# A streaming-encoder trunk on eight cores: x loaded turned, keys projected first, the FoX bias in zero rows, and the output product begun between attention steps

## The chip, the cores and the metric

The kernel runs on all 8 cores of one Trainium2 chip. Each core computes its own 32 of the 256 output rows and receives no data from the others. The metric is the device time of the slowest core, in microseconds (us); lower is better. A core has TensorE (matmul), VectorE, ScalarE, GpSimd and SyncE, which work in their own order and meet at semaphores. In the profile they are PE (and PEld, its weight loads), DVE, ACT, POOL and SP.

## The reference

Two layers, each a mixer and an expert channel mixer (PEER), with a residual around each. This document is about the mixer of layer 0 and what follows it:

```python
h = rmsnorm(x, norm_mix[0])
proj = h @ w_in                       # qa, ka, va, fa (gates), qd, kd, vd
log_f = log_sigmoid(fa + f_bias); cum = cumsum(log_f)
# FoX: 8 heads of 64, causal
logits = qa @ ka.T * scale + (cum[q] - cum[k]);  out_a = softmax(logits) @ va
# diff: 4 heads, two maps each, chunk-causal, rotary on 16 of 64 columns
out_b = (softmax(q1 @ k1.T * scale) - lam * softmax(q2 @ k2.T * scale)) @ vd
out_b = rmsnorm(out_b, subln) * (1 - lam_init)
x = x + concat([out_a, out_b]) @ w_out
# PEER: 8 heads choose 16 of 16384 experts per row by top-k of query-key scores
x = x + sum_k gate_k * gelu(u[e_k] . h2) * v[e_k],  h2 = rmsnorm(x, norm_ffn[0])
```

Inputs are fp32: x (256, 1024), weights (1024, n), and per layer 16,384 expert rows u and v of 1,024 each.

## The kernel before

**Work and tiles.** A core orders the 256 tokens so that its own are in row tile 0 of 128 rows. Queries need row tile 0 alone; keys and values need both. The weights of layer 0's mixer come in eight blocks of 1024 x 512 (2,048 KB each): QD, KD, VD (diff), QF, KF, VF (FoX) and two halves of the output weight. An fp32 product is made of three products in a rounded type: each block is split into a high part by ScalarE (L608, `w_hi`) and a low part by VectorE (L894, `w_lo`), in four quarters, and TensorE adds high x high (L1247), low rows x high (L1254) and high rows x low (L1262 or L1259). One row tile of a block is 24 such matmuls.

**Order.** A hand-written list, `FIRST`, is walked by TensorE, ScalarE and VectorE, each of which does its part of every item: ("split", m, q) is quarter q of block m, ("in", b, tt) the projection, ("begin", ...) its first half, ("T", b, tt) the turn of rows into columns, ("step", k) one attention step. A step k makes the logits and the softmax of head pair k, turns the probabilities of pair k - 2 and multiplies those of pair k - 3 by the values. Pairs 0 to 3 are diff, 4 to 7 FoX. At k = 7 VectorE also makes the inverse root of the four diff heads (L851 to L856) and their gains (L992), which gives `mix_ready`. ("mixT", half) turns the mixed rows.

```python
FIRST += split(6, 2) + [("begin", VF, 1), ("step", 6)] + split(6, 3) + [("in", VF, 1), ("step", 7), ("step", 8)] + split(7, 0)
FIRST += [("begin out", 0), ("step", 9), ("begin out", 1), ("step", 10), ("mixT", 0), ("mixT", 1)] + split(7, 1, 2, 3)
```

TensorE's results of the items "in", "T", "f", "cum", "mixT" and "out" go in turn through three PSUM banks (`JOBS`, `bank_of`); a bank is used again once ScalarE has copied its last content (`mm_out`). FoX's bias is a product of its own: `station` x `moving` (L1337), made by `gate_operands` (L941, L944), before q x k (L1339).

**Loads.** SyncE issues the loads in one order and waits before each block until the block that held its place was used:

```python
BEFORE[BLOCK["pq", 0, 3]] = BLOCK["out", 0, 0]
...
                elif BEFORE[n] is not None:
                    sp.wait_ge(mm_done, LAST_USE[BEFORE[n]] + 1)
```

Blocks 2 and 3 of layer 0's PEER queries ("pq") take the places of output half 0, two blocks of layer 1 those of half 1.

**PEER.** After the output product x is turned again, queries and scores are made, and VectorE routes (L1005 to L1077). For each of 128 picks GpSimd gathers one u and v row for each of 128 partitions, 1,024 KB, into one of 7 slots (L577); VectorE makes the dot product (L1095), ScalarE the gate (L738 to L742), TensorE adds v (L1452), which frees the slot. Layer 1 has 32 picks.

## Time and profile before

| | |
|---|---|
| median of 3 runs | 712.11 us (708.91 to 712.17) |
| the profiled execution | 708.56 us, its slowest core's span 706.4 us |
| spans of the other cores | 696.4 to 705.1 us |
| PE, DVE, ACT, POOL busy | 476.5, 379.0, 257.2, 178.2 us |
| DMA | 218.32 MB, mean 309 GB/s |
| first gather of layer 0 | at 128.66 us |

Rows of a timeline read: start, duration (both us; of several instructions from the first's start to the last's end), engine, line, operation, output <- inputs, shape, count, and in brackets how long the engine rested before and what ended the rest. A window's DMA share is the mean busy share of the core's 16 DMA engines. Durations of matmuls overlap: the distance from start to start tells the pace. An fp32 matmul is shown as two instructions.

### The profile page before, as it was taken

The numbers are of one execution on the slowest core, as the hardware profiler recorded it, in microseconds if no ns is written. First come the engines' busy times: TensorE is split into PE (matmuls) and PEld (weight loads), VectorE is DVE, ScalarE is ACT, GpSimd is POOL, SyncE is SP. The second block draws the span as 40 slices with busy tenths as digits, with TensorE's granted clock in tenths as the row PEclk, the third lists the DMA queues.
The fourth block names the chain that finished last, engine by engine and source line by source line (L and its number), as shares of the span: only waits on it lengthen the run. The fifth ranks groups of instructions, "written<-read, shape, count | busy, mean of one in ns | idle before, by whom it ended". The sixth has DMA issues, their size and how long they took to land.

```text
span 706.4 us, 6162 instructions; the slowest of 8 cores (696.4 to 706.4 us)
## 1 busy us (share of the span) xinstructions
PE 476.5 (67%) x1885; PEld 249.0 (35%) x1885; DVE 379.0 (54%) x965; ACT 257.2 (36%) x710; POOL 178.2 (25%) x172
## 2 busy tenths in 40 slices
PE   4999999988647757567486397486666786433332
PEld 3787777964213222122132142132222543200000
DVE  5567655844474473564654734834434218848444
ACT  5466653143243332342242333332233232524222
POOL 1000000413214324324243243153320002352520
PEclk9999999999979979979989889899999998555555
DMA  9984756999999999999999999999998997999993
GB/s 269 305 294 149 219 169 188 319 328 343 339 341 324 337 332 320 346 337 331 340 338 340 343 330 348 335 329 343 340 342 303 308 356 251 315 343 344 341 334 148
DMA packets 28064, 218.32 MB, mean 309 GB/s; under 512 B 3200, under 2 KB 3584, under 8 KB 4480
## 3 DMA queue, kind: packets, MB, share of 16 engines
...
q10 hardware_dynamic: 96, 0.07, 0.0%
HBM read 217.79 MB, written 0.13 MB: 308 GB/s over the span
## 4 chain that ended last, share of the span: by engine, by line
DMA 49%; PE 23%; DVE 11%; issue 8%; ACT 7%; POOL 1%; SPq 0%; POOLq 0%; ACTq 0%; DVEq 0%
DMA slots<-uv,route 43%; PE ps_lg L1452 9%; DMA ring<-w 5%; PE ps_mm L1247 2%; PE ps_mm L1254 1%; PE ps_mm L1262 1%; ACT L738 1%; PE ps_mm L1405 1%; ACT diag L742 1%; PE ps_mm L1394 1%; DVE product L1095 1%; PE ps_lg L1339 1%; ACT gates L739 1%; POOL slots L577 1%; DMA slots<-x 1%
## 5 line engine op out<-in xcount | busy, mean ns | idle before, releaser
L1452 PE MATMUL ps_lg<-slots,diag 128*128 128x512 f32 x512 | 258.5, 644 | 133.0 <-ACT diag L742 132.8
L1095 DVE SCALAR_TENSOR_TENSOR product<-slots,h_rows 128x1024 bf16<-128x1024 f32 x160 | 194.2, 1225 | 233.9 <-DMA slots<-uv,route 233.9
L577 POOL DMA_INDIRECT slots<-uv,route x160 | 172.9, 1081 | 445.5 <-PE ps_lg L1452 256.7
L1452 PEld LDWEIGHTS ps_lg<-slots,diag 128*128 128x128 f32 x512 | 96.4, 202 | 293.7 <-ACT diag L742 208.0
L738 ACT ACTIVATE gates<-dots 128x1 f32<-128x1 f32 x160 | 32.0, 200 | 257.2 <-DVE product L1095 257.0
L1447 PE MATMUL ps_lg<-slots,diag 128*32 128x256 f32 x256 | 32.6, 619 | 61.5 <-ACT diag L742 60.0
L742 ACT ACTIVATE diag<-cf,gates 128x128 f32<-128x128 f32 (+1 forms) x160 | 61.7, 385 | 5.2
L894 DVE TENSOR_TENSOR w_lo<-ring,w_hi 128x1024 fp32r<-128x1024 f32 x32 | 37.7, 1221 | 23.5 <-ACT w_hi L608 23.5
L739 ACT ACTIVATE gates<-gates,route 128x1 f32<-128x1 f32 x160 | 47.1, 294 | 5.2
L608 ACT ACTIVATE w_hi<-ring 128x1024 fp32r<-128x1024 f32 x32 | 32.0, 1051 | 16.1 <-DMA ring<-w 16.1
L1447 PEld LDWEIGHTS ps_lg<-slots,diag 128*32 128x32 f32 x256 | 6.9, 139 | 87.6 <-ACT diag L742 85.1
L1247 PE MATMUL ps_mm<-w_hi,h_hi 128*128 128x512 f32 x80 | 34.1, 426 | 3.8 <-ACT w_hi L608 3.6
L1254 PE MATMUL ps_mm<-w_hi,h_lo 128*128 128x512 f32 x80 | 32.8, 410 | 0.0
L738 ACT ACT_TABLE_LOAD x10 | 12.8, 1283 | 31.7 <-DVE product L1095 31.7
L881 DVE TENSOR_TENSOR h_t<-ps_lg,cf 128x512 f32<-128x512 f32 x10 | 6.9, 691 | 27.6 <-PE ps_lg L1223 27.3
L1262 PE MATMUL ps_mm<-w_lo,h_hi 128*128 128x512 f32 x80 | 20.4, 389 | 0.0
L1247 PEld LDWEIGHTS ps_mm<-w_hi,h_hi 128*128 128x128 f32 x80 | 16.1, 201 | 8.3 <-issue 4.4
L1254 PEld LDWEIGHTS ps_mm<-w_hi,h_lo 128*128 128x128 f32 x80 | 16.1, 201 | 3.0
L1394 PE MATMUL ps_mm<-h_t,ring 128*128 128x128 f32 x128 | 15.4, 276 | 1.2 <-issue 1.2
L1262 PEld LDWEIGHTS ps_mm<-w_lo,h_hi 128*128 128x128 f32 x80 | 15.0, 188 | 3.2
L1394 PEld LDWEIGHTS ps_mm<-h_t,ring 128*128 128x128 f32 x128 | 14.8, 192 | 1.4 <-issue 1.4
L678 ACT ACTIVATE slots<-ps_lg,neg_max 128x256 f32<-128x256 f32 x16 | 7.5, 471 | 16.2 <-DVE neg_max L963 16.2
...
## 6 DMA issues: line engine op xcount, KB each, us to landing
...
route<-masks SPq DMA_DIRECT2D x1, 640.0 KB, 20.7
```

Of the source, the lines that this page charges most:

```text
L577: pool.indirect_dma_start(out=slots[:, s * 2 * D:(s + 1) * 2 * D], out_offset=None, in_=uv[l], in_offset=bass.IndirectOffsetOnAxis(ap=idx[ ...
L738: link(act.activation(gates[:, k:k + 1], dots[:, k:k + 1], ACT.Gelu_apprx_tanh))
L739: link(act.activation(gates[:, k:k + 1], gates[:, k:k + 1], ACT.Copy, scale=weight[:, k:k + 1]))
L742: act.activation(diag[:, i % DIAGS, 0:width], spread, ACT.Copy, scale=gates[:, k:k + 1]).then_inc(diag_ready, 1)
L894: dve.tensor_tensor(lo, raw, hi.bitcast(F32), ALU.subtract).then_inc(w_lo_ready, 1)
L1095: dve.scalar_tensor_tensor(out=product[:, k % 2, :], in0=slot(i)[0], scalar=1.0, in1=h_rows[:], op0=ALU.mult, op1=ALU.mult, accum_out=dots ...
L1247: pe.matmul(bank, rows_hi[:, c], hi[:, c], start=(c == 0 and not begun), stop=False)
L1254: pe.matmul(bank, rows_lo[:, c], hi[:, c], start=False, stop=False)
L1262: ins = pe.matmul(bank, rows_hi[:, c], lo[:, c], start=False, stop=(c == C - 1))
L1394: ins = pe.matmul(bank[:, b * P:(b + 1) * P], w[:, c, at:at + P], h_t[:, c, 0:P], start=(c == 0), stop=(c == C - 1))
L1447: ins = pe.matmul(ps_lg[j * OWN:(j + 1) * OWN, 0, 0:PART], diag[:, i % DIAGS, 0:OWN], slot(i)[1][:, j * PART:(j + 1) * PART], start=(k == ...
L1452: ins = pe.matmul(ps_lg[:, half, :], diag[:, i % DIAGS, :], slot(i)[1][:, half * COLS:(half + 1) * COLS], start=(k == 0), stop=(k == PICKS ...
```

## The change

- x comes a second time, turned (`x_t`, 1,024 KB), straight into `h_t`, whose layout changes to row tile, chunk, row. TensorE's turns of x go; VectorE multiplies by the gain in place. x itself is loaded behind the first block.
- The blocks' order is KD, VD, QD, QF, KF, VF. Rotary is done for each row tile by itself. The gates are made with 32 columns in four column strips (`w_f` is 128 KB, it was 512) and folded by a turn ("fT").
- FoX's keys are kept apart (`k_fox`), one copy for each of a pair's two heads, with the bias rows in the 64 partitions that were zero; `q_pad` likewise. The station products go.
- FoX's probabilities are normalized by VectorE before they are turned; the value product has the values as the stationary side, so its result is already turned. ScalarE copies it to `mix_hi`, VectorE makes `mix_lo`. Only the diff heads are turned ("mixT").
- The output product is cut in pieces between steps 8, 9 and 10 (`out_chunks`). x is not added by a matmul; VectorE adds it (`add_out`), where ScalarE copied.

```diff
+KD, VD, QD, QF, KF, VF = range(6)
 RING = 3
...
-FIRST = split(0) + [("root",)] + split(1) + [("in", QD, 0)] + split(2) + [("in", KD, 0), ("in", KD, 1)] + split(3)
-FIRST += [("f",), ("in", VD, 0), ("in", VD, 1)] + split(4) + [("in", QF, 0), ("cum",), ("T", QD, 0), ("T", KD, 0), ("T", KD, 1)]
+FIRST = [("squares",), ("root",), ("in", KD, 0)] + split(1) + [("rope", KD, 0), ("in", KD, 1), ("rope", KD, 1), ("f",)]
+FIRST += [("in", VD, 0), ("fT",), ("abs",)] + split(2) + [("lam",), ("logs",), ("in", VD, 1), ("T", KD, 0), ("T", KD, 1)] + split(3)
+FIRST += [("in", QD, 0), ("rope", QD, 0), ("log",)] + split(4) + [("in", QF, 0), ("cum",), ("T", QD, 0)]
 FIRST += [("begin", KF, 0), ("step", 0)] + split(5, 0) + [("in", KF, 0), ("step", 1)] + split(5, 1)
 FIRST += [("T", QF, 0), ("begin", KF, 1), ("step", 2), ("T", KF, 0)] + split(5, 2) + [("in", KF, 1), ("step", 3)] + split(5, 3)
 FIRST += [("begin", VF, 0), ("T", KF, 1), ("step", 4)] + split(6, 0, 1) + [("in", VF, 0), ("step", 5)]
-FIRST += split(6, 2) + [("begin", VF, 1), ("step", 6)] + split(6, 3) + [("in", VF, 1), ("step", 7), ("step", 8)] + split(7, 0)
-FIRST += [("begin out", 0), ("step", 9), ("begin out", 1), ("step", 10), ("mixT", 0), ("mixT", 1)] + split(7, 1, 2, 3)
+FIRST += split(6, 2) + [("begin", VF, 1), ("step", 6)] + split(6, 3) + [("in", VF, 1), ("step", 7)] + split(7, 0) + [("step", 8)]
+FIRST += [("mixT",)] + split(7, 1) + [("outs", 0, 0, 4), ("step", 9)] + split(7, 2) + [("outs", 1, 0, 4), ("outs", 0, 4, 7)]
+FIRST += [("step", 10)] + split(7, 3) + [("outs", 1, 4, 7), ("outs", 0, 7, 8), ("outs", 1, 7, 8)]
...
             sp.dma_start(cf[:], consts).then_inc(consts_in, 16)
-            sp.dma_start(xo[:], x[0:P, :]).then_inc(x_in[0], 16)
-            sp.dma_start(x_rest, x[P:T, :]).then_inc(x_in[1], 16)
...
+            def load_turned(tt):
+                sp.dma_start(h_t[:, tt].rearrange("p c t -> p (c t)"), x_t[tt]).then_inc(x_t_in[tt], 16)
...
                 half = C * COLS // 2 if n in HALVED else 0
                 if half:
+                    load_turned(0)
                     sp.dma_start(block_place(n)[:, 0:half], w[n][:, 0:half]).then_inc(w_half, 16)
+                    load_turned(1)
                 sp.dma_start(block_place(n)[:, half:], w[n][:, half:]).then_inc(w_full[PLACE[n]], 16)
-            for n in range(2):
-                load_block(n)
+            load_block(0)
+            sp.dma_start(xo[:], x[0:P, :]).then_inc(x_in[0], 16)
+            sp.dma_start(x_rest, x[P:T, :]).then_inc(x_in[1], 16)
+            load_block(1)
...
-                    copy(k_t[:, pairs, tt * P:(tt + 1) * P], bank).then_inc(mm_out, 1)
+                    if b == KD:
+                        copy(k_t[:, :, tt * P:(tt + 1) * P], bank).then_inc(mm_out, 1)
+                        return
+                    copy(k_fox[0:HD, :, 0, tt * P:(tt + 1) * P], bank[0:HD])
+                    copy(k_fox[HD:P, :, 1, tt * P:(tt + 1) * P], bank[HD:P]).then_inc(mm_out, 1)
...
+                u = k - LEAD - 1
+                if DIFF_HEADS <= u < PAIRS:
+                    act.wait_ge(pv_done, u + 1)
+                    copy(mix_hi[:, u, :], ps_pv[:, u % 4 * P:(u % 4 + 1) * P]).then_inc(mix_hi_ready, 1)
...
+                bank = ps_mm[:, J["mixT",] % BANKS, :]
+                dve.tensor_tensor(mix_lo[:, 0:4, :], bank.rearrange("p (c t) -> p c t", c=4), mix_hi[:, 0:4, :].bitcast(F32),
                                   ALU.subtract).then_inc(mix_lo_ready, 1)
+            def add_out(half):
+                dve.wait_ge(mm_done, J["out", 0, half] + 1)
+                to = xo[:, half * COLS:(half + 1) * COLS]
+                dve.tensor_tensor(to, to, ps_mm[:, J["out", 0, half] % BANKS, :], ALU.add).then_inc(mm_out, 1)
...
             def gate_operands():
                 dve.wait_ge(mm_out, J["cum",] + 1)
-                dve.tensor_scalar(moving, cum, cf[:, CF["mv_scale"]], cf[:, CF["mv_add"]], ALU.mult, ALU.add)
-                for h in range(FOX_HEADS):
-                    scale, add = (cf[:, CF[name].start + h:CF[name].start + h + 1] for name in ("st_scale", "st_add"))
-                    ins = dve.tensor_scalar(station[:, h, :], cum[:, 0:P], scale, add, ALU.mult, ALU.add)
+                for m in range(2):
+                    rows = slice(HD * (1 - m), HD * (2 - m))
+                    both = cum[rows].unsqueeze(1).to_broadcast([HD, PAIRS - DIFF_HEADS, T])
+                    dve.tensor_scalar(k_fox[rows, :, m, :], both, cf[rows, CF["mv_scale"]], cf[rows, CF["mv_add"]], ALU.mult, ALU.add)
+                    for p in range(PAIRS - DIFF_HEADS):
+                        scale, add = (cf[rows, CF[name].start + 2 * p + m:CF[name].start + 2 * p + m + 1] for name in ("st_scale", "st_add"))
+                        ins = dve.tensor_scalar(q_pad[rows, DIFF_HEADS + p, m, :], cum[rows, 0:P], scale, add, ALU.mult, ALU.add)
                 ins.then_inc(bias_ready, 1)
...
+                    else:
+                        e = ex[:, u % 3, :].rearrange("p (m k) -> p m k", m=2)
+                        dve.tensor_tensor(e, e, rden[:, u, :].unsqueeze(2).to_broadcast([P, 2, T]), ALU.mult)\
+                            .then_inc(probs_ready, 1)
...
-                        to = mix[:, u * P:(u + 1) * P].rearrange("p (m e) -> p m e", m=2)
-                        dve.tensor_tensor(to, pv.rearrange("p (m e) -> p m e", m=2),
-                                          rden[:, u, :].unsqueeze(2).to_broadcast([P, 2, HD]), ALU.mult).then_inc(pv_out, 1)
+                        dve.wait_ge(mix_hi_ready, u - DIFF_HEADS + 1)
+                        dve.tensor_tensor(mix_lo[:, u, :], pv, mix_hi[:, u, :].bitcast(F32), ALU.subtract).then_inc(pv_out, 1)
                 if k == DIFF_HEADS + LEAD + 1:
                     dve.wait_ge(sq_diff_done, 1)
...
             for tt in range(TT):
+                dve.wait_ge(x_t_in[tt], 16)
                 for half in range(2):
-                    turned_out(0, tt, half)
-            for at in H_SPLIT[0:2 * TT]:
-                rows_lo(*at)
+                    cs = slice(4 * half, 4 * half + 4)
+                    dve.tensor_tensor(h_t[:, tt, cs, :], h_t[:, tt, cs, :], gain_t[:, 0, cs].unsqueeze(2).to_broadcast([P, 4, P]),
+                                      ALU.mult).then_inc(h_t_ready, 1)
+                for at in H_SPLIT[2 * tt:2 * tt + 2]:
+                    rows_lo(*at)
+                for q in range(2 * tt, 2 * tt + 2):
+                    split_lo(0, q)
             for item in FIRST:
                 if item[0] == "split":
...
+            def out_chunks(half, first, end):
+                m = SPLITS["out", 0, half]
+                n = PLACE[BLOCK["out", 0, half]]
+                lo = w_lo[:, n, :].rearrange("p (c n) -> p c n", c=C)
+                hi = w_hi[:, m % HI_RING, :].rearrange("p (c n) -> p c n", c=C)
+                if first == 0:
+                    begun["out", half] = bank_of("out", 0, half)
+                    pe.wait_ge(mm_out, J["mixT",] + 1)
+                bank = begun["out", half]
+                for c in range(first, end):
+                    q = c * QUARTERS // C
+                    pe.wait_ge(w_hi_ready, m * QUARTERS + q + 1)
+                    if c >= DIFF_HEADS:
+                        pe.wait_ge(mix_hi_ready, c - DIFF_HEADS + 1)
+                    pe.matmul(bank, mix_hi[:, c], hi[:, c], start=(c == 0), stop=False)
+                    pe.wait_ge(w_lo_ready, m * QUARTERS + q + 1)
+                    pe.matmul(bank, mix_hi[:, c], lo[:, c], start=False, stop=False)
+                for c in range(first, end):
+                    if c >= DIFF_HEADS:
+                        pe.wait_ge(pv_out, c + 1)
+                    else:
+                        pe.wait_ge(mix_lo_ready, 1)
+                    ins = pe.matmul(bank, mix_lo[:, c], hi[:, c], start=False, stop=(c == C - 1))
+                if end == C:
+                    ins.then_inc(mm_done, 1)
             def gates():
                 pe.wait_ge(gates_in, 16)
...
+                    j = c % COPIES
+                    ins = pe.matmul(bank[j * OWN:(j + 1) * OWN, 0:T], wf_s[:, c, :], h_t[:, :, c, :], start=(c < COPIES),
+                                    stop=(c >= C - COPIES))
+                ins.then_inc(mm_done, 1)
+            def turn_gates():
+                pe.wait_ge(mm_out, J["f",] + 1)
+                pe.wait_ge(fold_ready, 1)
+                bank = bank_of("fT")
                 for tt in range(TT):
-                    for c in range(C):
-                        ins = pe.matmul(bank[:, tt * P:(tt + 1) * P], h_t[:, c, tt * P:(tt + 1) * P], wf_s[:, c, :],
-                                        start=(c == 0), stop=(c == C - 1))
+                    ins = pe.matmul(bank[:, tt * P:(tt + 1) * P], f_parts[:, tt * P:(tt + 1) * P], fold[:], start=True, stop=True)
                 ins.then_inc(mm_done, 1)
...
                 if k in (0, DIFF_HEADS):
-                    pe.wait_ge(mm_out, J["T", KF if k else KD, 1] + 1)
+                    pe.wait_ge(mm_out, (J["T", KF, 1] if k else J["T", QD, 0]) + 1)
...
-                        if not diff:
-                            pe.matmul(o[:, m, :], station[:, 2 * (k - DIFF_HEADS) + m, :], moving, start=False, stop=False,
-                                      skip_group_check=True)
-                        ins = pe.matmul(o[:, m, :], q_pad[:, k, m, :], k_t[:, k, :], start=False, stop=(m == 1),
-                                        skip_group_check=True)
+                        keys_of = k_t[:, k, :] if diff else k_fox[:, k - DIFF_HEADS, m, :]
+                        ins = pe.matmul(o[:, m, :], q_pad[:, k, m, :], keys_of, start=False, stop=(m == 1), skip_group_check=True)
...
+                    pe.wait_ge(probs_ready, u + 1)
                     if u < DIFF_HEADS:
-                        pe.wait_ge(probs_ready, u + 1)
                         src, blocks = pr[:, u % 2, :], TT
                     else:
-                        pe.wait_ge(exp_done, u + 1)
                         src, blocks = ex[:, u % 3, :], 2 * TT
...
+                    at, cols = u % DIFF_HEADS * P, slice(u % 4 * P, (u % 4 + 1) * P)
+                    if u < DIFF_HEADS:
                         for kb in range(TT):
-                            ins = pe.matmul(ps_pv[:, u % 4 * P + m * n:u % 4 * P + (m + 1) * n],
-                                            p_t[:, u % 2, (m * TT + kb) * P:(m * TT + kb + 1) * P],
-                                            v[:, kb, at + m * n:at + (m + 1) * n], start=(kb == 0), stop=(kb == TT - 1))
+                            ins = pe.matmul(ps_pv[:, cols], p_t[:, u % 2, kb * P:(kb + 1) * P], v_rows[VD][:, kb, at:at + P],
+                                            start=(kb == 0), stop=(kb == TT - 1))
+                    else:
+                        for kb in range(TT):
+                            for m in range(2):
+                                ins = pe.matmul(ps_pv[m * HD:(m + 1) * HD, cols], v_rows[VF][:, kb, at + m * HD:at + (m + 1) * HD],
+                                                p_t[:, u % 2, (m * TT + kb) * P:(m * TT + kb + 1) * P], start=(kb == 0), stop=(kb == TT - 1))
...
```

## Rows read from the trace of the kernel before

**Rows 1.** Windows: us; PE, PEld, DVE, ACT, POOL busy; PEclk; DMA share; GB/s.

```profile
12.80:18.40 5.60, 5.59 (x13) 4.49 (x14) 5.32 (x8) 2.82 (x3) 0.00 (x0) 1.00 1.00 342
...
57.10:107.00 49.90, 47.17 (x249) 37.98 (x249) 29.78 (x79) 29.19 (x71) 0.00 (x0) 1.00 0.61 177
107.00:112.60 5.60, 5.60 (x25) 4.65 (x26) 4.07 (x4) 2.69 (x3) 0.00 (x0) 1.00 0.07 23
112.60:118.00 5.40, 5.40 (x26) 4.41 (x25) 0.00 (x0) 0.60 (x1) 0.00 (x0) 1.00 0.68 215
118.00:128.66 10.66, 9.84 (x85) 9.27 (x84) 7.94 (x37) 3.17 (x8) 0.00 (x0) 1.00 1.00 292
128.66:160.00 31.34, 27.51 (x193) 22.43 (x192) 20.35 (x69) 9.23 (x27) 9.97 (x10) 1.00 0.99 330
160.00:530.00 370.00, 244.87 (x516) 94.73 (x515) 191.22 (x449) 123.18 (x384) 122.62 (x118) 0.91 0.99 337
```

**Rows 2.** Timeline of SyncE's queue: start us, us, what was issued.

```profile
112.67 0.33 SPq L520 DMA_DIRECT2D ring<-w  x1
...
118.11 0.33 SPq L520 DMA_DIRECT2D ring<-w  x1
```

**Rows 3.** Timeline of GpSimd: start us, us, instruction, idle before it.

```profile
128.66 1.11 POOL L577 DMA_INDIRECT slots<-uv,route  x1 [124.47 <-DVE route L1023]
...
151.77 0.94 POOL L577 DMA_INDIRECT slots<-uv,route  x1 [14.12 <-PE ps_lg L1452]
```

**Rows 4.** Timeline of ScalarE, 0 to 100 us.

```profile
31.86 3.90 ACT L608 ACTIVATE w_hi<-ring 128x1024 fp32r<-128x1024 f32 x4 [6.43 <-DMA ring<-w]
...
41.28 3.91 ACT L608 ACTIVATE w_hi<-ring 128x1024 fp32r<-128x1024 f32 x4 [4.37 <-DMA ring<-w]
...
55.88 1.19 ACT L608 ACTIVATE route<-ps_mm 64x512 f32<-64x512 f32 x2
...
77.75 0.60 ACT L608 ACTIVATE slots<-ps_mm 128x512 f32<-128x512 f32 x1 [0.32 <-PE ps_mm L1223]
...
98.87 1.08 ACT L608 ACTIVATE slots<-ps_tr 128x512 f32<-128x512 f32 x2
```

**Rows 5.** Timeline of TensorE's matmuls, 12 to 100 us.

```profile
12.81 0.77 PE L1247 MATMUL ps_mm<-w_hi,h_hi 128*128 128x512 f32 x1 [2.66 <-ACT w_hi L608]
...
55.86 1.06 PE L1223 MATMUL ps_mm<-cf,slots 128*128 128x128 f32 x8 [1.31 <-ACT slots L608]
...
57.12 0.50 PE L1247 MATMUL ps_mm<-w_hi,h_hi 128*128 128x512 f32 x1 [0.20 <-ACT route L608]
...
78.41 0.39 PE L1333 MATMUL ps_lg<-cm 128*128 128x512 bf16 x1 [0.69 <-ACT slots L608]
...
78.63 0.59 PE L1337 MATMUL ps_lg<-slots 128*128 128x256 f32 x2
...
79.50 0.59 PE L1337 MATMUL ps_lg<-slots 128*128 128x256 f32 x2
...
97.16 1.00 PE L1366 MATMUL ps_pv<-slots 128*128 128x64 f32 x8
```

**Rows 6.** Timeline of VectorE, 57 to 102 us.

```profile
57.21 2.13 DVE L944 TENSOR_SCALAR slots<-slots,cf 128x128 f32<-128x128 f32 x8
...
66.55 0.35 DVE L972 TENSOR_SCALAR slots<-slots,rden 128x256 f32<-128x256 f32 x1
...
97.03 0.69 DVE L962 TENSOR_REDUCE neg_max<-ps_lg 128x2 f32<-128x512 f32 x1
...
98.48 0.16 DVE L851 TENSOR_SCALAR ms<-sums_diff 128x4 f32<-128x4 f32 x1
...
100.66 1.14 DVE L992 SCALAR_TENSOR_TENSOR gain<-gain,rstd,route 128x128 f32<-128x128 f32 x4
```

**Rows 7.** Timelines of TensorE and VectorE in layer 1.

```profile
587.76 3.64 PE L1405 MATMUL ps_mm<-ring,h_t 128*32 128x512 f32 x32
...
569.92 0.69 DVE L1186 TENSOR_TENSOR slots<-slots 128x512 f32<-128x512 f32 x1
```

179 lines of the change are left out of this document (84 added, 95 removed).

## The prediction, made before the changed kernel was run

> **What bounds the kernel now.** I read the windows by stage first, then the queue of weight loads on SyncE, then GpSimd's gathers, then the engines' own order from 12 to 107 us. In the windows, the column to read is the DMA share. Behind the first stages it falls to 0.07 between 107.0 and 112.6 us, is 0.68 in the next stretch, and from 118 us to 530 us it is 0.98 to 1.00 without a gap [rows 1]. SyncE's issues say why the DMA engines rest and when they start again: the loads of query blocks 2 and 3 wait for the places that output half 0 occupies, and leave from 112.67 on; the two blocks behind output half 1 leave at 118.11 [rows 2]. The first gather leaves at 128.66 [rows 3]. So the DMA engines are full 16 us before the first gather. Work behind 112.67: four blocks of 2.10 MB, then layer 0's 128 gathers of 1.05 MB, 142.6 MB; at the 337 GB/s of the long window [rows 1] that is 423 us, which ends at 536. The last window of full share ends at 530. The whole of layer 0 is therefore set by one moment, the end of output half 0 (call it X, 112.5 now, issue 112.67), and not by the first gather. An edit is worth what it does to X.
>
> Before X, TensorE sets the pace: 47.2 us busy of 49.9 between 57.1 and 107.0, and 5.60 of 5.60 after it [rows 1].
>
> **The change, step by step.** A split matmul of 512 columns costs 0.225 us (25 in 5.60 us [rows 1]), so 24 of them, one row tile of a block or one half of the output product, cost 5.4.
>
> *Loads.* x_t adds 1,024 KB ahead and w_f shrinks from 512 to 128 KB: 640 KB more are in front of the third block (QD now). Between the split of the third block (31.86) and of the fourth (41.28), both of which began when the block landed [rows 4], lay scan, gain and the block, 2,816 KB or 2.88 MB in 9.42 us: 306 GB/s. So 640 KB are 2.15 us: the third block lands at 34.0, the fourth (QF) at 43.4, the fifth (KF), 6.85 us behind it, at 50.3.
>
> *Start.* The first half block has 512 KB less in front of it, 1.7 us, so TensorE begins near 11.1 instead of 12.81 [rows 5]. The second half block has the same bytes in front as before, so the four quarters are complete near 17 as now. I put the end of KD's row tile 0 at 20.5 and of tile 1 at 25.9; the next part shows that the loads hold the stage, so neither enters the sum.
>
> *Gates.* The 32 instructions of the old gate product go. The new one is 16 instructions in four column strips; 32 such of 512 columns took 3.64 us [rows 7], 0.11 each: about 1.8 us. VD tile 0 ends at 33.1, tile 1 at 38.8. ScalarE has the third block's split at 34.0 to 37.9, behind it the gate logarithms (2.3 with a table load), then VD's copy (0.7; unscaled 0.60 [rows 4]): 40.9, and QD waits for that bank. QD ends 46.4, QF 51.9, the cumulated sum and T QD 53.3. The fifth block's split ends at 50.3 + 3.9 = 54.2, the QF copy behind it 54.9. "Begin KF" stands at 55.0, against 57.12 [rows 5]: **minus 2.1**, and the DMA, not TensorE, holds it there. TensorE's own savings ahead of that (the 16 transposes of x, the gate product) are covered by these loads.
>
> *Steps 0 to 3.* Nothing goes from TensorE. On VectorE the bias was nine instructions, eight of them in 2.13 [rows 6], 2.5 in all. Now it is two instructions over 1,024 elements and eight of 128. From 128 to 256 elements the rows go from 0.27 to 0.35 [rows 6]; the slope of an unboosted pass puts 1,024 at 1.2, so 2.4 + 2.1 = 4.5, until 60.0. Bounds: 0.85 each if the slope between those two rows (0.65 ns) held, 1.2 as taken. Step 0's maximum is 0.9 late by this, of which 0.5 reaches TensorE at "begin KF 1" through the exponentials: **plus 0.5**. T KF is evicted in two half-height pieces, as T QD is (1.19 for two against 0.60 for one [rows 4]), and step 4 waits for it: **plus 0.6**. Step 4 starts at 78.41 - 2.1 + 0.5 + 0.6 = 77.4 [rows 5].
>
> The Trainium skill (VectorE: DVE Perf Modes, the tier table) has tensor_scalar on fp32 in SBUF at 2x, 1,227 ns for 2,048 elements; by it the two would be near 0.75 each and the 0.5 of the last paragraph nearly nothing.
>
> *Steps 4 to 7.* Each loses its two station products, 0.87 (two pairs at 0.59 busy, 0.43 apart: 78.63 to 79.50 in all for a product pair and its query pair [rows 5]); four steps, **minus 3.5**. Step 7's second half stood 18.75 after step 4 (97.16 [rows 5]); now 15.3, plus 0.3 because the VF copy is behind the four squares of the diff heads on ScalarE: 92.95. The logits of step 7 are done at 92.1. FoX's value product keeps eight instructions: 0.85, as before. Bound: half, if the two column halves run side by side.
>
> The Trainium skill (TensorEngine Tiling (Array Packing), When to Use Tiling) promises up to 2x from column tiling where the stationary side is at most 64 wide, which the turned product is. By it each of the last two value products would save 0.4 and X would be 0.8 earlier. The strip row [rows 7] shows four-way overlap of 512 columns, but at 0.11 an instruction, which is what these already take.
>
> *The turn of the diff heads.* Here the new order costs. In step 7 VectorE now normalizes pair 6 (128x512, 0.69 [rows 7]), and then its subtraction for pair 4 waits for ScalarE's mix_hi copy, which is behind the exponentials and the p_t copy. From the start of the maximum to the p_t copy is 1.84 (97.03 to 98.87 [rows 4, 6]): p_t from 94.1 to 94.7, mix_hi 95.05, subtraction 95.35. Behind that stand the root and four products, 98.48 to 101.80 [rows 6], 3.3 us: the mix is ready at 98.6. TensorE wants it at 95.1 (pair 5's value product itself waits for the subtraction until 95.4). Turn 0.45, ScalarE's copy 0.6 + 0.1: the output product begins at 99.8. **4.7 us of TensorE are empty.** Before, this root was covered by the last three steps; the cover is gone.
>
> *The output product.* It is still 48 matmuls; the two fp32 products of x, the second turn and its wait go. But 21 matmuls of half 1, 4.7 us, now stand ahead of half 0's last three, where all 24 stood behind X. From 99.8: half 0 chunks 0 to 3, 2.7; turn and value product of step 9, 1.3; half 1 chunks 0 to 3, 2.7; half 0 chunks 4 to 6, 2.05; value product of step 10, 0.85: 109.4. Then half 1 chunk 6 needs the last quarter of the last block, which both engines split only after step 10: ScalarE's pair-7 copy 0.3, split 1.05, VectorE 1.22: 112.05, where TensorE would be at 110.3. **1.7 empty.** One high product, three low ones 0.9: 113.0; half 0 chunk 7, 0.7: **X = 113.7.** Half 1 ends at 114.4.
>
> *Behind it.* VectorE adds two halves (0.69 each) where ScalarE copied (0.60); the last is near equal. The first gather moves with half 1, 117.9 to 114.4: 125.1 instead of 128.66. It then shares the engines with blocks that are still in flight, so it is worth nothing.
>
> Sum: X moves by 113.7 - 112.5 = **plus 1.2**. By steps: start -2.1, late operands +1.1, station -3.5, the VF copy +0.3, and +5.4 from step 7's second half to X, which took 15.3 (97.16 to 112.5) and takes 20.7 (92.95 to 113.7): 6.4 empty and 4.7 of half 1 come in, 5.7 of old waits, products and turns go. The profiled execution took 708.56 us (span 706.4): 709.8. The median of the runs is 712.11, 3.55 above it: **713.3**.
>
> **The rivals.**
> *The first gather sets the end.* Then -3.6, 708.5. For it: GpSimd paused 14.1 us behind its seventh gather, until 151.77 [rows 3], and routing hangs on the first product. Against it: share 1.00 and 0.99 in the windows before and behind [rows 1]. 0.12.
> *The operands hide.* Two-way value products, cheap bias, or a shorter chain into the root: if 3.5 of the 6.4 empty us are filled, X is 110.2 and the time 709.8; if all, 707. 0.18.
> *TensorE's clock falls in the emptiness* (the other side). In the stretch from 12.81, behind a rest of 2.66 us [rows 5], 13 matmuls took 5.59 us, 0.43 each, the pace of 1.2 GHz, with the granted clock shown as 1.00 [rows 1]; later ones go 0.225 apart, the pace of 2.4 GHz. The new rest in front of the output product is 4.7 us in 8. If its first 12 matmuls run at 0.43, X is 2.4 later: 715.7, the edge; all 24 of the first two groups: 718. Against it: the matmuls behind the rest of 1.31 us before 55.86 ran at full pace [rows 5]. It decides from 12 slow matmuls. 0.13.
> *Block 3 of the queries comes late.* TensorE's order has its product ahead of the first "add", which frees slots. Earlier gathers slow it by 3 to 4 us. From X on 8.4 MB and seven gathers, 7.3 MB, last 48 us at 330 GB/s, to 162; the refill was at 151.77. Only a delay over 10 us starves the engines; 1 us each beyond. 0.07.
> The forecast has 0.50.
>
> **From this the numbers.** A measurement of this kernel can tell about 0.5%, 3.6 us. Below 708.5: half of the second rival, half of the first and of the error of a 100 us chain: 0.18. Above 715.7: most of the clock rival, the late block, and the forecast's own upper side (each us that the fifth block lands later goes straight into X): 0.22. Within: 0.60. Range 708 to 717.5, from "nearly all emptiness filled" to "the clock falls for 20 matmuls".
>
> **What would show it.** The fifth block's split starting at 50 with a wait on DMA; "begin KF" at 55; step 4 at 77.4; VectorE idle before pair 4's subtraction; TensorE idle 2 to 3 us before the mix turn; the last quarter's low part as the last wait; SyncE's issue of query blocks 2 and 3 near 113.9; first gather near 125; DMA share 0.98 and more from there. The forecast is wrong if X is below 110, or if the share has holes behind X.

## The result, and the profile after

The changed kernel takes **721.77 us** (median; 717.51 to 728.59, ten runs) against 710.67 us for the kernel before in the same sitting (707.03 to 712.17): a ratio of 1.0157, 95% interval 1.0123 to 1.0191. Measured once more, later, it was 1.0152 (1.0109 to 1.0196). Forecast were 713.3 us and, as the far end, 717.5. It is slower by 11 us, and above the range.

The profiled execution took 718.88 us. All rows here are of core 0 (span 709.7 us), to stand beside the rows of before. First SyncE: the issues of query blocks 2 and 3, which wait for the end of output half 0.

```profile
122.40 0.33 SPq L528 DMA_DIRECT2D ring<-w  x1
...
123.25 0.43 SPq L528 DMA_DIRECT2D ring<-w  x1
```

GpSimd's first gather:

```profile
133.96 1.11 POOL L587 DMA_INDIRECT slots<-uv,route  x1 [130.28 <-DVE route L1058]
```

The windows by stage (busy time of each engine, granted clock of TensorE, DMA share, GB/s):

```profile
40.00:60.00 20.00, 15.99 (x62) 13.04 (x63) 12.49 (x23) 14.07 (x20) 0.00 (x0) 0.83 0.65 240
100.00:118.00 18.00, 14.50 (x70) 10.75 (x69) 8.58 (x24) 5.73 (x11) 0.00 (x0) 0.72 0.30 96
118.00:122.00 4.00, 3.05 (x12) 1.95 (x13) 1.52 (x2) 1.18 (x2) 0.00 (x0) 1.00 0.01 4
122.00:128.66 6.66, 6.17 (x45) 5.03 (x43) 5.77 (x17) 1.58 (x5) 0.00 (x0) 1.00 0.81 295
128.66:160.00 31.34, 26.42 (x220) 24.95 (x220) 20.08 (x85) 7.51 (x21) 8.10 (x8) 0.98 0.99 316
160.00:530.00 370.00, 244.94 (x517) 95.57 (x518) 192.09 (x450) 124.22 (x387) 121.47 (x119) 0.91 0.99 338
```

The picture behind X is the old one, only later. The DMA engines rest until the half is done (share 0.01 from 118 to 122), then they are full, at 338 GB/s in the long window, where it was 337 [rows 1]. X, the issue of query blocks 2 and 3, was at 112.67 on this core [rows 2] and is at 122.40; over the eight cores its mean went from 112.9 to 123.4, 10.5 us, and the mean span grew from 701.5 to 711.8, 10.3 us. So the moment that the prediction chose does set the time. What failed is its size: 10.5 where 1.2 was forecast.

Where it went is told by TensorE's waits from 20 to 123 us (line and what it waited for: us in total, times, longest). There were 5.4 us of them before, the longest 1.3; now there are 12.8:

```profile
PE ps_mm L1288 <- ACT slots L618: 4.1, 1, 4.1
PE ps_mm L1264 <- DVE gain L1027: 2.0, 1, 2.0
PE ps_lg L1401 <- ACT slots L618: 1.9, 1, 1.9
PE ps_tr L1417 <- DVE slots L1011: 1.5, 1, 1.5
PE ps_pv L1434 <- ACT slots L618: 0.9, 1, 0.9
PE ps_mm L1345 <- DVE w_lo L922: 0.8, 1, 0.8
```

And by its timeline, where the distance from start to start tells the pace:

```profile
44.01 0.80 PE L1288 MATMUL ps_mm<-w_hi,h_hi 128*128 128x512 f32 x1 [4.12 <-ACT slots L618]
...
48.44 0.63 PE L1288 MATMUL ps_mm<-w_hi,h_hi 128*128 128x512 f32 x1
...
58.73 0.47 PE L1288 MATMUL ps_mm<-w_hi,h_hi 128*128 128x512 f32 x1
...
81.18 0.39 PE L1401 MATMUL ps_lg<-cm 128*128 128x512 bf16 x1 [1.88 <-ACT slots L618]
...
97.55 0.66 PE L1434 MATMUL ps_pv<-slots 128*64 128x128 f32 x8 [0.93 <-ACT slots L618]
99.73 0.66 PE L1417 MATMUL ps_tr<-cf,slots 128*128 128x128 f32 x4 [1.53 <-DVE slots L1011]
101.14 1.12 PE L1434 MATMUL ps_pv<-slots 128*64 128x128 f32 x8 [0.75 <-DVE mix_lo L1021]
104.28 1.12 PE L1264 MATMUL ps_mm<-cf,gain 128*128 128x128 f32 x4 [2.02 <-DVE gain L1027]
106.13 0.77 PE L1343 MATMUL ps_mm<-w_hi,mix_hi 128*128 128x512 f32 x1 [0.73 <-ACT mix_hi L618]
106.69 0.63 PE L1345 MATMUL ps_mm<-w_lo,mix_hi 128*128 128x512 f32 x1
...
120.49 0.50 PE L1345 MATMUL ps_mm<-w_lo,mix_hi 128*128 128x512 f32 x1 [0.77 <-DVE w_lo L922]
```

QD begins at 44.01 behind a rest of 4.12 us, and its first 12 matmuls, to 49.30, start 0.43 us apart instead of 0.225 (0.59 behind the very first). "Begin KF" is at 58.73, step 4 at 81.18. The output product begins at 106.13; its first eight matmuls again start 0.43 us apart, and the first 12 take 4.97 us, to 111.10. Those two places are what the granted clock of 0.83 and 0.72 in the windows shows.

What QD waited for is in ScalarE's timeline:

```profile
34.32 3.91 ACT L618 ACTIVATE w_hi<-ring 128x1024 fp32r<-128x1024 f32 x4
41.14 0.20 ACT L680 ACTIVATE lam_sum<-lam_sum 128x2 f32<-128x2 f32 x1 [2.91 <-DVE lam_sum L947]
...
41.67 1.28 ACT L683 ACT_TABLE_LOAD   x1
42.96 0.42 ACT L683 ACTIVATE route<-route 128x256 f32<-128x256 f32 x1
43.29 0.67 ACT L618 ACTIVATE slots<-ps_mm,rstd 128x512 f32<-128x512 f32 x1
...
52.86 3.89 ACT L618 ACTIVATE w_hi<-ring 128x1024 fp32r<-128x1024 f32 x4
...
96.72 0.68 ACT L618 ACTIVATE slots<-ps_mm,rstd 128x512 f32<-128x512 f32 x1
```

and in VectorE's, with the stretch before the output product below it:

```profile
35.42 4.63 DVE L922 TENSOR_TENSOR w_lo<-ring,w_hi 128x1024 fp32r<-128x1024 f32 x4
39.97 0.55 DVE L944 CAST cm<-route 128x768 bf16<-128x768 f32 x1
...
40.82 0.29 DVE L947 TENSOR_REDUCE lam_sum<-route 128x2 f32<-128x128 f32 x1
...
59.56 0.82 DVE L973 TENSOR_SCALAR slots<-slots,cf 64x1024 f32<-64x1024 f32 x1
60.29 1.16 DVE L976 TENSOR_SCALAR route<-slots,cf 64x128 f32<-64x128 f32 x4
...
96.86 1.23 DVE L922 TENSOR_TENSOR w_lo<-ring,w_hi 128x1024 fp32r<-128x1024 f32 x1 [2.69 <-ACT w_hi L618]
98.00 0.68 DVE L994 TENSOR_REDUCE neg_max<-ps_lg 128x2 f32<-128x512 f32 x1
...
100.91 0.16 DVE L879 TENSOR_SCALAR ms<-sums_diff 128x4 f32<-128x4 f32 x1
...
103.08 1.14 DVE L1027 SCALAR_TENSOR_TENSOR gain<-gain,rstd,route 128x128 f32<-128x128 f32 x4
```

Read the two together. VectorE has the third block's split first (35.42 to 40.0) and only behind it the lambda sums. ScalarE's logarithms begin with the exponential of those sums (L680), so they wait 2.91 us, then load a table, then copy VD's second row tile at 43.29, and that copy frees the bank that QD wants. The third block itself was not late: its split follows ScalarE's copies without a wait for DMA, and so does the fifth block's at 52.86.

### The profile page after: what moved, and what is told of

The parts are those of the page before. It is cut to its first block, busy times and chain, and to the rows that moved or that the text cites. A ratio compares the mean times of both kernels' runs of the same rounds, so it can differ in the third digit from the quotient of the medians.

```text
span 716.8 us, 6083 instructions; the slowest of 8 cores (705.6 to 716.8 us)
## 1 busy us (share of the span) xinstructions
PE 471.9 (66%) x1833; PEld 241.5 (34%) x1833; DVE 384.1 (54%) x975; ACT 258.7 (36%) x714; POOL 175.6 (24%) x172
## 4 chain that ended last, share of the span: by engine, by line
DMA 44%; PE 20%; DVE 16%; issue 9%; ACT 8%; POOL 2%; SPq 0%; POOLq 0%; ACTq 0%; DVEq 0%
DMA slots<-uv,route 41%; PE ps_lg L1519 10%; DMA ring<-w 3%; DVE w_lo L922 3%; POOL slots L587 2%; ACT L760 1%; ACT w_hi L618 1%; PE ps_mm L1288 1%; PE ps_mm L1472 1%; ACT diag L764 1%; PE ps_mm L1295 1%; ACT slots L618 1%; DVE product L1130 1%; ACT slots L692 1%; ACT gates L761 1%
## 5 line engine op out<-in xcount | busy, mean ns | idle before, releaser
L587 POOL DMA_INDIRECT slots<-uv,route x160 | 171.1, 1070 | 459.1 <-PE ps_lg L1519 258.4
L922 DVE TENSOR_TENSOR w_lo<-ring,w_hi 128x1024 fp32r<-128x1024 f32 x32 | 37.9, 1222 | 22.4 <-ACT w_hi L618 22.3
L1288 PE MATMUL ps_mm<-w_hi,h_hi 128*128 128x512 f32 x80 | 36.3, 454 | 17.1 <-ACT w_hi L618 13.1
L1295 PE MATMUL ps_mm<-w_hi,h_lo 128*128 128x512 f32 x80 | 34.7, 434 | 0.0
L760 ACT ACT_TABLE_LOAD x10 | 12.8, 1283 | 31.6 <-DVE product L1130 31.5
L618 ACT ACTIVATE slots<-ps_mm,rstd 128x512 f32<-128x512 f32 x11 | 7.5, 684 | 19.0 <-PE ps_mm L1303 10.1
L1130 DVE DVE_READ_ACCUMULATOR product<-slots,h_rows 128x1 f32 x160 | 13.2, 83 | 0.0
## 6 DMA issues: line engine op xcount, KB each, us to landing
ring<-w SPq DMA_DIRECT2D x2, 1024.0 KB, 10.5
```

The source lines that it names most:

```text
L587: pool.indirect_dma_start(out=slots[:, s * 2 * D:(s + 1) * 2 * D], out_offset=None, in_=uv[l], in_offset=bass.IndirectOffsetOnAxis(ap=idx[ ...
L618: return act.activation(dst, src, ACT.Copy, scale=scale)
L760: link(act.activation(gates[:, k:k + 1], dots[:, k:k + 1], ACT.Gelu_apprx_tanh))
L922: dve.tensor_tensor(lo, raw, hi.bitcast(F32), ALU.subtract).then_inc(w_lo_ready, 1)
L1130: dve.scalar_tensor_tensor(out=product[:, k % 2, :], in0=slot(i)[0], scalar=1.0, in1=h_rows[:], op0=ALU.mult, op1=ALU.mult, accum_out=dots ...
L1288: pe.matmul(bank, rows_hi[:, c], hi[:, c], start=(c == 0 and not begun), stop=False)
```

## The experiments

The theory: time follows X one to one; X is late by three things in a row, the wait for the lambda sums (with TensorE's clock falling in it), the diff heads' root in front of the mix turn (again with the clock), and half 1's matmuls ahead of half 0's last. All ratios are to the kernel before, timed beside.

**The loads later, the kernel before otherwise.**

```diff
-BEFORE[BLOCK["pq", 0, 3]] = BLOCK["out", 0, 0]
+BEFORE[BLOCK["pq", 0, 3]] = BEFORE[BLOCK["pq", 0, 2]] = BLOCK["out", 0, 1]
```

> The kernel before, with one edit: the loads of query blocks 2 and 3 wait for output half 1 instead of half 0, so they leave near 118.1 us instead of 112.7. No engine other than SyncE changes its order. Theory (the moment at which the DMA engines fill up sets layer 0): plus 5.4 us, a ratio near 1.0076. Rival (the first gather sets it): 0, as long as the first gather stays near 128.7; a small loss if the later query blocks hold TensorE.

Measured: 1.0081 (1.0049 to 1.0113). The issue moved by 5.6 us in the mean, and the ratio is 5.8 us. The windows of core 0 show the hole that was made, nothing before 118:

```profile
112.60:118.00 5.40, 5.40 (x26) 4.46 (x25) 0.62 (x1) 0.60 (x1) 0.00 (x0) 1.00 0.00 0
118.00:128.66 10.66, 9.84 (x76) 8.90 (x75) 6.22 (x26) 2.79 (x7) 0.00 (x0) 1.00 0.63 200
```

Behind the hole the DMA share is 0.98 and 0.99 again, from 128.66 to 530. No engine but SyncE changed its order. The issue of these loads sets the time.

**The first gather later, the kernel before otherwise.** GpSimd waits for one more of VectorE's parts of the index list before its first gather.

```diff
-pool.wait_ge(idx_ready, index_events(l, r) + (1 if r == 0 else 2))
+pool.wait_ge(idx_ready, index_events(l, r) + (1 if r == 0 and l else 2))
```

> The kernel before, with one edit: GpSimd waits for all 16 picks of head 0 before its first gather, so it starts near 135.4 us instead of 128.7, while the block loads leave as before. Theory (DMA engines full from 112.7 on by the block loads alone until about 139): 0, at most plus 1. Rival (the first gather sets it): plus 6.7 us, a ratio of 1.0094.

Measured: 1.0004 (0.9985 to 1.0023), with the first gather at 136.44 on core 0 (128.66 before, [rows 3]) and the DMA share at 0.99 all the same:

```profile
118.00:128.66 10.66, 9.84 (x81) 9.06 (x80) 7.13 (x31) 2.79 (x7) 0.00 (x0) 1.00 0.99 289
128.66:160.00 31.34, 28.54 (x198) 23.55 (x197) 20.67 (x74) 9.73 (x28) 10.77 (x10) 0.95 0.99 332
```

The rival in which the first gather sets the end is refuted.

**Half 0 finished before half 1 goes on.**

```diff
-[("outs", 1, 4, 7), ("outs", 0, 7, 8), ("outs", 1, 7, 8)]
+[("outs", 0, 7, 8), ("outs", 1, 4, 7), ("outs", 1, 7, 8)]
```

> The changed kernel, with one edit: after step 10 the last chunk of output half 0 comes ahead of the rest of half 1, so half 0 ends about 2.5 to 3 us earlier, and half 1 and the first gather 0 to 0.5 later. Theory (half 0's end sets layer 0): minus 2.5 to 3 us against the changed kernel, so 719 where that is 721.8, a ratio of 1.012 to the kernel before instead of 1.0157. Rival (the first gather sets it): 0 to plus 0.5 against the changed kernel, 1.016.

Measured: 1.0083 (1.0046 to 1.012); X 120.2 in the mean, 3.2 earlier. It is clearly no loss, and the time fell by more than X did (5.3 us where 2.5 to 3 were expected), which the interval of either ratio leaves room for.

**The lambda sums ahead of the third block's split.**

```diff
-("fT",), ("abs",)] + split(2) + [("lam",), ("logs",), ...
+("fT",), ("lam",), ("abs",)] + split(2) + [("logs",), ...
```

> The changed kernel, with one edit: VectorE makes the lambda sums (and the bf16 masks) ahead of the split of the third block instead of behind it. Theory: ScalarE's logarithms waited 2.9 us for them and TensorE rested 4.1 us before QD, and the 14 matmuls behind that rest ran at 0.43 us. With the sums early the rest is near 1.2 us and the matmuls run at 0.225: minus 2.9 and minus 2.8, so the end of output half 0 is 5.5 us earlier and the time 716, a ratio near 1.008. Rival (loads hold this stage, as I forecast: the fifth block lands near 50): minus 1 to 2 only, with ScalarE waiting on DMA for the fourth or fifth block. Second rival: the clock does not depend on the rest, then minus 2.9 and the slow matmuls stay.

Measured: 1.0085 (1.0052 to 1.0119); X 119.4, 4.0 earlier, where 5.5 were expected. On core 0, QD:

```profile
42.15 0.50 PE L1288 MATMUL ps_mm<-w_hi,h_hi 128*128 128x512 f32 x1 [1.00 <-ACT slots L618]
42.49 0.39 PE L1295 MATMUL ps_mm<-w_hi,h_lo 128*128 128x512 f32 x1
42.72 0.40 PE L1288 MATMUL ps_mm<-w_hi,h_hi 128*128 128x512 f32 x1
```

Three of the four microseconds of rest are gone, and so is the slow pace. QF then ends at 53.17 on this core, where it ended at 57.52. Two things held the gain down on other cores. ScalarE now waits for a load between 43 and 51 us on six of the eight (0.79 and 0.51 us on core 2), so the rival had a part in it. And on four of them, cores 2, 3, 5 and 6, TensorE goes at half pace behind the rest before step 4, which costs 1.6 us each. On core 2:

```profile
77.60 0.39 PE L1401 MATMUL ps_lg<-cm 128*128 128x512 bf16 x1 [1.97 <-ACT slots L618]
77.83 1.72 PE L1405 MATMUL ps_lg<-slots,route 128*128 128x256 f32 x4
```

The same four matmuls take 1.03 us at full pace. Steps 4 and 5 begin 6.15 us apart on this core, and 4.52 in the changed kernel.

**TensorE kept busy in that rest.** Nothing is sooner ready here; 17 matmuls fill the wait.

```diff
-("T", KD, 0), ("T", KD, 1)] + split(3)
+("T", KD, 0), ("T", KD, 1), ("warm", 17)] + split(3)
...
+for n in range(count):
+    pe.matmul(ps_lg[:, 0, :], h_hi[0][:, 0], h_hi[0][:, 0:4], start=True, stop=True)
```

> The changed kernel, with 17 matmuls of 4 columns' width ahead of QD (128x128 by 128x512 shape kept, results never read) between the turns of KD and QD's first row tile, so that TensorE has work in the 4.0 us for which it waits for the gate logarithms. In the changed kernel QD then begins with 14 matmuls 0.427 us apart and goes on at 0.225. Theory: the pace follows what TensorE did before; all of QD's matmuls go 0.225 apart, QD ends 2.8 us earlier, and so does output half 0: 123.4 becomes 120.6 and the ratio to the kernel before 1.0157 becomes 1.012. Rival: the slow pace comes from something else at that place (the split or the logarithms on the other engines); then the 14 stay at 0.43, and nothing moves: 1.016.

Measured: 1.0073 (1.0041 to 1.0104); X 120.4, 3.0 earlier, 2.8 expected. The ratio was expected at 1.012 and is lower than that by more than its interval. On core 0, the filling and QD behind it:

```profile
41.65 4.11 PE L1330 MATMUL ps_lg<-h_hi 128*128 128x512 f32 x17
45.94 0.50 PE L1288 MATMUL ps_mm<-w_hi,h_hi 128*128 128x512 f32 x1 [0.18 <-ACT slots L618]
46.27 0.39 PE L1295 MATMUL ps_mm<-w_hi,h_lo 128*128 128x512 f32 x1
46.50 0.40 PE L1288 MATMUL ps_mm<-w_hi,h_hi 128*128 128x512 f32 x1
```

QD begins later here than at 44.01 because this core was 2 us behind by its gate product (28.34; 26.34 in the changed kernel). ScalarE's logarithms wait for VectorE's sums as before (2.92 us), and QD's first 12 matmuls take 2.87 us on this core, where they took 5.29; on the other seven it is 2.85 to 2.87. So the slow pace came from TensorE's own rest, and the clock is a cost apart: about 3 us.

**The root in VectorE's idle time.** The root (L879 to L884) at the end of step 6, the four gain products ahead of pair 4's subtraction, and the split of output half 0's last quarter (VectorE's part is the one at 96.86 above) behind step 7 on both engines. Of this the diff shows the root's new place:

```diff
-if k == DIFF_HEADS + LEAD + 1:
+if k == DIFF_HEADS + LEAD:
     inverse_root(rstd[:, RSTD_DIFF:RSTD_DIFF + DIFF_HEADS], sums_diff[:], P)
```

> The changed kernel, with the inverse root of the diff heads' squares on VectorE at the end of step 6 instead of step 7, the four gain products ahead of pair 4's subtraction, and the last quarter's low part of VF behind step 7. Theory: the turn of the mix waits for VectorE's chain (maximum, normalization, subtraction, 11 small instructions of the root, four products); with the root done in VectorE's idle time before it, the mix is ready near 102.8 instead of 106.15 on core 2, and TensorE, which has pair 5's value product until 103.7, turns it at 103.9 instead of 106.2: output half 0 ends 2.3 us earlier and the ratio is near 1.012; if the shorter rest also spares the 12 matmuls at 0.43 us behind it, 4.7 us and 1.009. Rival: the output product waits for something else behind that turn (the low parts of the weights), and the ratio stays at 1.016.

Measured: 1.011 (1.0073 to 1.0148); X 121.5, 1.9 earlier. On core 2, for which the numbers were given, the output product began at 105.11 where it had begun at 108.05. The mean gain is near the 2.3 us of the first case, not the 4.7 of the second: the clock still falls. What the moved split gave and what the root gave was not told apart.

**The output product whole behind step 10.**

```diff
-FIRST += [("mixT",)] + split(7, 1) + [("outs", 0, 0, 4), ("step", 9)] + split(7, 2) + [("outs", 1, 0, 4), ("outs", 0, 4, 7)]
-FIRST += [("step", 10)] + split(7, 3) + [("outs", 1, 4, 7), ("outs", 0, 7, 8), ("outs", 1, 7, 8)]
+FIRST += [("mixT",)] + split(7, 1) + [("step", 9)] + split(7, 2)
+FIRST += [("step", 10)] + split(7, 3) + [("outs", 0, 0, 8), ("outs", 1, 0, 8)]
```

> The changed kernel with one part undone: nothing of the output product is begun between steps; half 0 and then half 1 stand whole behind step 10. The residual is still added by VectorE and FoX's part still comes out turned. Theory: what stands in front of half 0's end decides. Steps 9 and 10 are then over by 110.5 on core 2, half 0's 24 matmuls take 5.4 us, up to 2.6 more if TensorE's clock is down, so half 0 ends between 116 and 118.5 instead of 123.4 to 124.5, and the time is 5 to 7.5 us less: a ratio of 1.006 to 1.009. Half 1 then ends near where it does now. Rival: the work between steps fills rests that would be empty otherwise, and undoing it costs as much as half 1's 21 matmuls give back: 1.016.

Measured: 1.0079 (1.0051 to 1.0108); X 119.0, 4.4 earlier, the ratio in the range of the theory and X 0.5 above it. Begun between the steps, the product costs 4 us by itself. Two more rests (0.82 and 0.86 us) open in steps 9 and 10 without those matmuls.

**The three mends together.** The sums early, the root early, the output product last.

> Three mends at once: the lambda sums ahead of the third block's split, the root early, and the output product whole behind step 10, half 0 first. Theory: the three are one behind the other on the way to the end of output half 0, so their gains add: 4.0 (measured) and 2.3 and about 6 from 123.4, near 111, against 112.9 in the kernel before: ratio 0.998, with 0.995 to 1.002 around it. Rival: with the root early and no products between the steps the last steps are held by ScalarE's copies and VectorE's subtractions, so the second and third gain overlap; then half 0 ends at 113 to 115 and the ratio is 1.001 to 1.005.

Measured: 0.9974 (0.9945 to 1.0003); X 112.8. The single gains, 4.0 + 1.9 + 4.4 = 10.3 us, and 10.6 together: they add nearly, as the theory has it (the table below takes 1 us off that); 111 was too low because the last gain had been put at 6. On seven cores ScalarE now waits for a load between 42 and 51 us, 0.3 to 2.0 us at a time.

**The changed kernel again.**

> The changed kernel once more, unaltered, beside the others of this call. In the six variants of it so far the ratio fell by 0.0020 to 0.0048 (1.5 to 3 us) more than the move of output half 0's end accounts for, all of them against the first measurement, 1.0157. If that first measurement was high by chance, this one is 1.012 to 1.014 and time follows the move of half 0's end one to one; if there is a second effect that each variant also removes, it stays at 1.016.

Measured: 1.0152 (1.0109 to 1.0196), X 123.8. The first measurement was not high by chance, and by the expectation this speaks for a second effect that each variant removes as well. What of it is left is looked at below the table.

**Four splits moved out of the way.**

```diff
-[("begin", KF, 0), ("step", 0)] + split(5, 0) + [("in", KF, 0), ("step", 1)] + split(5, 1)
+[("begin", KF, 0), ("step", 0), ("in", KF, 0)] + split(5, 0) + [("step", 1)] + split(5, 1)
...
-[("in", KF, 1), ("step", 3)] + split(5, 3)
-[("begin", VF, 0), ("T", KF, 1), ("step", 4)] + split(6, 0, 1)
+[("in", KF, 1), ("step", 3)]
+[("begin", VF, 0), ("T", KF, 1)] + split(5, 3) + [("step", 4)] + split(6, 0, 1)
```

In the last steps, not shown, the splits of the output blocks go one place or more back, the first of them behind step 8.

> The three mends, and four splits of later weight blocks put behind the copy or the step that TensorE waits for: VF's first quarter behind the copy of KF's first row tile, VF's last quarter behind the copy of KF's turned keys, and of the output blocks' quarters those that stood ahead of VectorE's normalization. With the three mends TensorE rested 0.93 us (core 2, before KF's second row tile), 1.97 (before step 4) and 1.98 + 1.48 (in steps 8 and 9). Theory: each of these rests contained a split of 1.05 us on ScalarE (or two of 1.2 on VectorE) that nobody was waiting for; so 0.9, 1.0 and 1.5 us go, half 0 ends near 109.5 instead of 112.8, and the ratio is 0.9925 to 0.994. Rival: the rests are the chains' own lengths, or the splits moved are wanted where they were; half 0 ends at 112 to 113 and the ratio stays at 0.997.

Measured: 0.9959 (0.9931 to 0.9986); X 111.6, between the two. The rest before KF's second row tile went. The one before step 4 stayed, 2.09 us: the copy of KF's turned keys stands behind step 3's exponentials as well, and these wait for VectorE's maximum. On cores 0, 1 and 5 TensorE went at half pace behind it, 1.6 us more. In the last steps the rests only changed places (2.58, 0.29 and 1.65 us on core 2).

**Kept busy in the last steps.** That kernel with 8, 6 and 3 matmuls on `w_hi` ahead of steps 8, 9 and 10.

> The kernel a_mended2 with 17 more matmuls whose results nobody reads, in the last steps' rests (8 ahead of step 8, 6 ahead of step 9, 3 ahead of step 10; 0.225 us each, 1.8, 1.35 and 0.7 us), into the bank that output half 0 will use. Theory: with three mends the clock fell at the value product behind these rests and came back after the fifth matmul of the output product, which cost about 1.1 us there and 0.5 on each of three value products and one turn; kept busy, TensorE goes on at 0.225: half 0 ends up to 2 us earlier than in a_mended2 and the ratio is up to 0.003 lower. Rival: the extra matmuls are longer than the rests that are left and stand in the way of turns and value products; half 0 ends 0 to 2 us later.

Measured: 0.9955 (0.9931 to 0.9979), X 110.0, 1.6 earlier than without. Core 2 of the kernel without, where the last steps run at half pace:

```profile
98.01 1.12 PE L1417 MATMUL ps_tr<-cf,slots 128*128 128x128 f32 x4 [2.58 <-DVE slots L1010]
...
106.78 0.63 PE L1345 MATMUL ps_mm<-w_lo,mix_hi 128*128 128x512 f32 x1
```

TensorE with the filling, core 0:

```profile
94.69 2.11 PE L1334 MATMUL ps_mm<-w_hi 128*128 128x512 f32 x8
97.34 0.66 PE L1425 MATMUL ps_tr<-cf,slots 128*128 128x128 f32 x4 [0.55 <-DVE slots L1010]
98.74 0.66 PE L1442 MATMUL ps_pv<-slots 128*64 128x128 f32 x8 [0.75 <-ACT slots L617]
```

Turns and value products take 0.60 to 0.66 on all eight cores, where most took 1.12, and the low-part matmuls of the output product start 0.46 apart from the first on (104.92, 105.39, 105.85; every second matmul). Without the filling the output product began at full pace on four cores (0, 1, 3, 6) and with 4 to 7 slow matmuls on the other four. Of the 1.6 us, though, 1.0 was there by the gate product, far ahead of the edit: it begins at 28.3 without and 27.3 with the filling, in the mean. That leaves 0.6 us for it, and in time the two kernels can't be told apart. This version and the one before it are faster than the kernel before, by 0.45 and 0.41%, small but with intervals that leave 1 out.

All of it beside X (mean issue over eight cores; the column "ratio in us" is the ratio less one, times 712; the last is X counted from the start of the gate product, which the kernel before does not have in this form):

| | X, us | against before | ratio in us | X from the gate product |
|---|---|---|---|---|
| kernel before | 112.9 | 0 | 0 | |
| loads later | 118.5 | +5.6 | +5.8 | |
| first gather later | 113.4 | +0.5 | +0.3 | |
| changed, again | 123.8 | +10.9 | +10.8 | 95.8 |
| root early | 121.5 | +8.6 | +7.8 | 93.7 |
| kept busy in QD's rest | 120.4 | +7.5 | +5.2 | 93.2 |
| half 0 first | 120.2 | +7.3 | +5.9 | 93.1 |
| sums early | 119.4 | +6.6 | +6.1 | 91.3 |
| output product last | 119.0 | +6.1 | +5.6 | 91.6 |
| three mends | 112.8 | -0.1 | -1.9 | 85.6 |
| four splits more | 111.6 | -1.3 | -2.9 | 83.3 |
| kept busy in the last steps | 110.0 | -2.9 | -3.2 | 82.7 |

None is further than 2.3 us from one to one, about the half width of an interval. But all the variants of the changed kernel lie on the same side. Of a second effect little is left by the mean span of the eight cores, over the same executions as the ratio: against the kernel before it is 10.2 us longer in the changed kernel, 0.7 below its X, and in the eight variants 0.8 to 1.7 below theirs. That is 1 us at most, and no run shows that it is more than chance.

The last column is there because each X is of one execution, and the gate product began anywhere from 27.0 to 28.3 us in the mean of the cores. Counted from it, the changed kernel had 96.2 and 95.8 in its two measurements, 96.0. From there the root gives 2.3 us, just as expected, the sums 4.7, the output product 4.4, together 11.4 where the three mends gave 10.4; and the filling in the last steps gives 0.6.

## Why the prediction was wrong, point by point

Two steps of the prediction failed. *Gates* let nothing stand between the third block's split and the logarithms, and "begin KF" came 3.7 us late. And TensorE's clock, which the sum left at full pace throughout, cost 5.4 us of pace in QD, the turn of the mix and the output product. The rest is a chain that was named and sized too small. On core 0, times of the prediction against the trace:

| | forecast | measured | late by this step |
|---|---|---|---|
| "begin KF" | 55.0 | 58.73 | 3.7 |
| step 4 | 77.4 | 81.18 | 0.1 |
| pair 4's value product | 92.95 | 97.55 | 0.8 |
| output product begins | 99.8 | 106.13 | 1.7 |
| X, the issue | 113.9 | 122.40 | 2.2 |

**What bounds the kernel: right.** X sets the time one to one, the first gather nothing.

***Loads* and *Gates*: the step that failed first.** The prediction let the fifth block hold "begin KF" at 55.0 and wrote minus 2.1; it is plus 1.6 (58.73 against 57.12 [rows 5]). No load was waited for. Two things were left out. The logarithms were placed right behind the split at 37.9, though their first instruction needs the lambda sums, which the new list puts behind VectorE's split: 2.91 us. And QD's first 12 matmuls ran at half pace: from 44.01 to 52.07 QD took 8.06 us, not 5.5. QD so ended at 52.07, not 46.4, 5.7 us late (3.1 of a late start, 2.6 of pace). The forecast had 1.7 us of slack in front of the fifth block, between 53.3 and 55.0, and these hid that much of it.

***Steps 0 to 3*: nearly right, by two errors.** The bias took 3.7 us, not 4.5: the pass over 1,024 elements took 0.82, at the low bound of 0.85, not 1.2. An estimate from the Trainium skill (VectorE: DVE Perf Modes, the tier table) had put it near 0.75, and the row is nearer to that. Against it stands the copy of KF's turned keys, which is behind a split and rests TensorE for 1.88 us, where 0.69 + 0.6 was forecast.

***Steps 4 to 7*: right in sum.** From step 4 to pair 4's value product 15.55 were forecast and 16.37 measured; the station products' 3.5 us did go in the main, since this stretch took 18.75 before. Of the 0.8 us more, 0.6 are the rest of 0.93 in front of that product, for which 0.3 had been put down: ScalarE copies VF's second row tile only at 96.72, behind the four squares of the diff heads (from 94.61) and behind a split (95.78, 1.05 us) that had not been counted. The bound taken for FoX's value product was the wrong one: eight instructions are over in 0.59 (111.63 to 112.22 in the trace), not 0.85. The Trainium skill (TensorEngine Tiling (Array Packing), When to Use Tiling) promises such overlap for a stationary side of 64, and here it holds.

***The turn of the diff heads*: the chain was named, and undersized.** From pair 4's value product to the last gain product were 5.65 us in the forecast (92.95 to 98.6) and are 6.67 (97.55 to 104.22): VectorE's split of a quarter (96.86, 1.23 us) stands ahead of the maximum and had not been counted. From there to the output product were 1.2 and are 1.9: the turn of the mix takes 1.12 us at half pace. TensorE rests 1.53 + 0.75 + 2.02 + 0.73 = 5.03 us behind pair 4's value product; 4.7 was forecast.

***The output product*: its clock was missed.** Its first 12 matmuls took 4.97 us (106.13 to 111.10) where 2.7 was counted: 2.3 us, as much as the last row of the table has in all. The rival "TensorE's clock falls in the emptiness" named this and began at just 12 matmuls, but with 0.13, and at one place of two. Against it had been said that a rest of 1.31 us did no harm [rows 5]. A rest of 1.88 does none either, at 81.18; but 4.12 us do, and so do rests of 0.93, 1.53 and 0.75 us in a row with little work between them. The Trainium skill (TensorE: Matmul & The Clock Gate, A second HAM failure mode: psum-queue depth-cycling) tells of this second kind, short idle times between groups of matmuls; the value product at 101.14 is the row for it, and here the idle times are waits for ScalarE and VectorE. Before step 4 the runs have both outcomes, core by core: of 53 rests of 1.86 to 1.93 us none was followed by half pace, of 27 rests of 1.97 to 2.09 us 14 were.

The two falls of the clock are 2.6 us in QD, 0.5 in the turn of the mix and 2.3 in the output product, 5.4 us of lost pace on this core, against the 8.5 us by which X missed the forecast; the slack in front of the fifth block hid 1.7 us of what went before it. The wait for the lambda sums and the longer chain are most of the rest.

**Half 1 ahead of half 0: counted, and right.** The prediction charged 4.7 us for the 21 matmuls; to undo the order gave 4.4, though two more rests, 1.7 us together, came in with it.

**Rivals.** The first gather: refuted. Operands that hide: no. A late third query block: the DMA share has no hole behind X (0.99 from 128.66), so no. The other side, by the clock: yes, together with a wait that none of the rivals had.

What stays open: why X differs by up to 5.7 us between cores of one execution (108.6 on core 0, 114.3 on core 4 in the kernel with four splits moved). 4.1 us of it are there by the gate product (26.33 and 30.40): on core 4 the matmuls of KD's second half block begin at 18.24 and go at half pace, on core 0 at 17.00 and at full pace. What decides that at the start was not varied, nor what decides the pace behind the rest before step 4.
